# A first block spread over all eight accumulator banks, in an encoder layer on eight cores

## The chip, the cores and the metric

One Trainium2 chip, all eight cores. Each core computes the keys and values of all 2048 positions for itself, and everything else for its own 256 positions. The metric is the device time of the slowest core in microseconds, and lower is better.

## The reference

```python
u = rms_norm(x, norm_mix_g)
q, k, v, bg, cg, hv = split(u @ w_in)              # six parts, 512 wide each
att = diff_attention(q, k, v, lam, rel_bias)       # 4 heads, T5 bias, two softmaxes per head
att = rms_norm(att, subln_g) * (1 - lam_init)
conv = bg * short_conv(cg * hv, conv_w)            # width 3
x = x + concat(att, conv) @ w_out
z = rms_norm(x, norm_ffn_g)
x = x + (silu(z @ w_gate) * (z @ w_up)) @ w_down
return rms_norm(x, final_g)
```

`x` is (1, 2048, 1024) in float32.

## The kernel before

Every float32 operand of a matmul is split into a high part (ACT, a copy to `fp32r`) and a low part (DVE, the difference), and each product is three matmuls (`PASSES`): high by high, high by low, low by high. GpSimd (POOL) sums squares and takes roots and SyncE (SP) issues nearly all DMAs, one after the other in the order written by hand. All waits are on hand-written semaphores.

The sequence is cut into four blocks of 512 positions, the 1024 channels into eight slices (`kt`). For a block, keys take 4 heads x 8 slices x 3 matmuls (`keys_kt`, L1237) and values 4 tiles of 128 positions x 8 slices x 3 (`values_kt`, L1245), each 128 x 512. There are eight accumulator banks: 0 to 3 hold the four heads of the keys, 4 and 5 alternate between value tiles, 6 and 7 take the mean of squares (`stats_of`, L1270), the root spread over the partitions (`spread_of`, L1279) and the chunks of the bias vector (`bias_chunk`, L1260).

The first block is computed while its data arrive. SP issues, slice after slice, `x` (L295), `w_k` (L296) and `w_v` (L299); the gain of the norm (L298) stands third, behind the first `x` and `w_k`. ACT splits `x` (L578) and `w_k` (L579), squares `x` (L583), and splits `w_v` (L585) of each slice. DVE takes `x_lo` (L863), `wk_lo` (L877) and `wv_lo` (L882). PE begins with 16 warm-up products, does the four high products of the keys of slice 0 (L1319), and then goes slice by slice: three passes for four heads, three passes for two of the four value tiles, 18 matmuls in a slice (L1320 to L1331). Value tiles 2 and 3 follow when all slices are there (L1334, L1336), with the five bias chunks between them, and then block 1 (L1339). ACT moves the chunks out of their banks (`keep_bias`, L594). The mean of block 1 waits for all five (`stats_of`, L1265).

Attention then goes over eight units (head, half of the own queries). For a unit, scores are biased (L1021, DVE), exponentials taken (ACT), their reciprocal sum formed (`recip`, L1028, DVE) and the two softmaxes mixed on POOL in two halves, each L503 then L506; PE transposes the result (`turn_group`, L1395), ACT and DVE split it (L688, L1034), and PE multiplies by the values (`mix_values`, L1409). In the last two units PE also begins the projection by `w_out` (`project`, L1434), whose rows are split on ACT (L723) and DVE (`split_w_out`, L1083). SP loads the values of a head in halves (`load_v`) and the rows of `w_out` (`load_w_out`, L367); the last half of the last head's values (L416) stands ahead of the last four rows of `w_out` (L419).

Of the kernel before, what the change touches and what calls it, by code (L numbers as in the profile page):

```python
# [41 lines left out]
V_FIRST = KEY_TILES // 2  # L42
W_OUT_SPLITS = {2: (0,), 3: (1,), 4: (2,), 5: (3,)}
# [38 lines left out]
def build(nc, x_blocks, x_own_t, x_own, norm_mix_g, w_k, w_v, w_own, lambda_q1, lambda_k1, lambda_q2, lambda_k2, subln_g,  # L82
# [5 lines left out]
    with ExitStack() as kept:  # L88
# [56 lines left out]
        k_part = [at(STAGE + 4 * K + 8 * K * n, f"k_{'hi' if n == 0 else 'lo'}", [P, HEADS, BANK], F32R) for n in range(2)]  # L145
        v_part = [at(STAGE + 20 * K + 8 * K * n, f"v_{'hi' if n == 0 else 'lo'}", [P, BLOCKS, ATT], F32R) for n in range(2)]
# [75 lines left out]

        def tile_bank(n):
            return banks[:, TILE_BANKS[n] if n < len(TILE_BANKS) else 4 + n % 4]
# [9 lines left out]
        w_rows_loaded = sems("w_v_w_out_and_w_down_loaded", DOWN_SLOTS)  # L234
        first_squared, first_added = sem("first_squared"), sem("first_added")
# [6 lines left out]
        v_done, v_hi_ready, v_lo_ready = map(sem, ("v_done", "v_hi_ready", "v_lo_ready"))  # L242
        v_pair_stored, V_BEFORE = first_loaded[4:6], 32
# [41 lines left out]
        def _(sp):  # L285
# [254 lines left out]
        def _(act):  # L540
# [68 lines left out]
            def v_hi(b, tt):  # L609
# [6 lines left out]
                nc.scalar.activation(v_part[0][:, tt], v_bank[n % 2], ACT.Copy, scale=rstd_col[:, n:n + 1]).then_inc(v_hi_ready, 1)  # L616
# [238 lines left out]
        def _(dve):  # L855
# [86 lines left out]
            def v_lo(b, tt):  # L942
                n = 4 * b + tt
                dve.wait_ge(v_hi_ready, n + 1)
                nc.vector.scalar_tensor_tensor(v_part[1][:, tt], v_bank[n % 2], rstd_col[:, n:n + 1],
# [8 lines left out]
            v_lo(0, 2)  # L954
            split_x(1, 2)
            v_lo(0, 3)
# [145 lines left out]
            for u in range(UNITS):  # L1102
# [3 lines left out]
                for g in range(GROUPS):  # L1106
# [3 lines left out]
                    if g == 1 and 0 < u < UNITS - 1:  # L1110
# [5 lines left out]
                    elif u + 2 == UNITS and g < GROUPS - 1:  # L1116
                        split_w_out(g + 1)
# [108 lines left out]
        def _(pe):  # L1226
            def keys_kt(b, kt):
# [3 lines left out]
                for h in range(HEADS):  # L1231
                    if kt == 0 and b:
                        pe.wait_ge(k_scaled_ready, HEADS * (b - 1) + h + 1)
                    for n, (w, x) in enumerate(PASSES):
                        if b == 0 and kt == 0 and n == 0:
                            continue
# [5 lines left out]
            def values_kt(b, tt, kt):  # L1242
                n = 4 * b + tt
                for i, (x, w) in enumerate(PASSES):
                    last = nc.tensor.matmul(v_bank[n % 2], x_part[b % 2][x][:, kt, tt * P:(tt + 1) * P], wv[w][:, kt],  # L1245
# [36 lines left out]
            def values_of(b, tt):  # L1282
                n = 4 * b + tt
                if n >= 2:
# [391 lines left out]
```

## Time and profile before

| | us |
|---|---|
| Three runs | 542.16, 542.92, 560.15 |
| Median | 542.92 |
| The profiled execution | 542.5 |
| Its span, first to last instruction, slowest core (core 4) | 540.7 |
| Busy: PE / weight loads / DVE / ACT / POOL | 525.5 / 440.8 / 300.8 / 256.7 / 147.5 |
| Spans of the eight cores | 536.1 to 540.7 |

The span is the profiler's; the execution's own time is 1.8 us longer, and that is the time that the runs are compared by. PE is busy in 97% of the span. Matmuls overlap, so the start of one and the start of the next tell more than the duration given for one.

### The profile page before, as it was taken

How to read it: one execution, taken by the hardware profiler on the slowest of the kernel's cores; microseconds unless marked ns; L12 is line 12 of the kernel's file. 1: busy time of each engine (PE TensorE's matmuls, PEld its weight loads, DVE VectorE, ACT ScalarE, POOL GpSimd, SP SyncE). 2: the span in 40 equal slices, each digit the busy share in tenths (PEclk: the TensorE clock that was granted, in tenths of full speed). 3: DMA queues.
4: the chain of work that ended last, by engine and by line, in shares of the span. 5: the costliest groups of instructions: out<-in, count | busy, mean ns of one | idle time of the engine just before them, and what ended most of it. 6: DMA issues, size and time to landing. Idle time of an engine off the chain costs nothing.

```text
span 540.7 us, 6830 instructions; the slowest of 8 cores (536.1 to 540.7 us)
## 1 busy us (share of the span) xinstructions
PE 525.5 (97%) x2677; PEld 440.8 (82%) x2677; DVE 300.8 (56%) x403; ACT 256.7 (47%) x374; POOL 147.5 (27%) x112
## 2 busy tenths in 40 slices
PE   8799999999999999999999989999999999999995
PEld 7687788888888889999788878788888888888883
DVE  1966805754315354468979956726645545378231
ACT  4765504453113455555687828446344354276121
POOL 0521600527100221558789881220000000000000
PEclk9899999999999999999999999999999999999998
DMA  7990851380619859897978498149445554386111
GB/s 166 251 254 19 235 222 37 118 309 3 156 27 284 318 161 328 237 292 239 316 239 233 122 280 299 76 165 319 176 162 196 221 199 156 155 300 180 65 39 39
DMA packets 42391, 102.67 MB, mean 190 GB/s; under 512 B 4020, under 2 KB 20404, under 8 KB 37684
## 3 DMA queue, kind: packets, MB, share of 16 engines
q1 hardware_dynamic: 42072, 101.72, 58.7%
q10 hardware_dynamic: 288, 0.52, 0.3%
q8 instruction: 21, 0.34, 0.2%
q14 instruction: 10, 0.08, 0.1%
HBM read 84.37 MB, written 17.86 MB: 189 GB/s over the span
## 4 chain that ended last, share of the span: by engine, by line
PE 85%; DVE 4%; issue 4%; ACT 2%; DMA 2%; POOL 2%; SPq 0%; POOLq 0%; DVEq 0%
PE banks L1556 22%; PE banks L1245 16%; PE banks L1237 16%; PE banks L1581 8%; PE banks L1358 8%; PE banks L1384 4%; PE banks L1409 3%; PE banks L1434 2%; DMA wk_raw<-in_w_k 2%; PE banks L1395 2%; DVE exp L1021 1%; PE banks L1565 1%; DVE a_t_lo L1034 1%; ACT exp L680 1%; DVE w_out_lo L1083 1%
## 5 line engine op out<-in xcount | busy, mean ns | idle before, releaser
L1556 PE MATMUL banks<-gate_up_hi,z_t_hi 128*128 128x512 f32 x176 | 70.6, 401 | 0.0
L1556 PE MATMUL banks<-gate_up_hi,z_t_lo 128*128 128x512 f32 x176 | 69.0, 392 | 0.0
L1556 PE MATMUL banks<-gate_up_lo,z_t_hi 128*128 128x512 f32 x176 | 68.8, 391 | 0.0
L1134 DVE TENSOR_TENSOR gate_up_lo<-gate_up_raw,gate_up_hi 128x2048 fp32r<-128x2048 f32 x21 | 48.1, 2291 | 31.1 <-ACT gate_up_hi L781 31.1
L863 DVE SCALAR_TENSOR_TENSOR x_lo<-x_raw,gain,x_hi 128x512 fp32r<-128x512 f32 x32 | 41.7, 1333 | 21.2 <-ACT sq L551 16.0
L1237 PE MATMUL banks<-x_hi,wk_hi 128*128 128x512 f32 x124 | 49.6, 400 | 3.0 <-DVE wk_lo L877 3.0
L534 POOL TENSOR_TENSOR row_rstd<-row_mean,neg_half 128x1 f32<-128x1 f32 x4 | 2.2, 549 | 180.3 <-DVE row_mean L1218 178.1
L1245 PE MATMUL banks<-wv_hi,x_hi 128*128 128x512 f32 x128 | 51.2, 400 | 0.0
L1237 PE MATMUL banks<-x_lo,wk_hi 128*128 128x512 f32 x128 | 50.8, 397 | 0.2 <-DVE x_lo L863 0.2
L1237 PE MATMUL banks<-x_hi,wk_lo 128*128 128x512 f32 x128 | 50.9, 398 | 0.0
L1245 PE MATMUL banks<-wv_lo,x_hi 128*128 128x512 f32 x128 | 50.2, 392 | 0.0
L1245 PE MATMUL banks<-wv_hi,x_lo 128*128 128x512 f32 x128 | 50.2, 392 | 0.0
L781 ACT ACTIVATE gate_up_hi<-gate_up_raw 128x2048 fp32r<-128x2048 f32 x22 | 42.0, 1914 | 9.3 <-DMA gate_up_raw<-in_w_gate_up 9.3
L506 POOL TENSOR_TENSOR exp<-exp,exp 128x1024 f32<-128x1024 f32 x16 | 40.2, 2510 | 1.3
L1556 PEld LDWEIGHTS banks<-gate_up_hi,z_t_lo 128*128 128x128 f32 x176 | 33.0, 188 | 7.3
L1556 PEld LDWEIGHTS banks<-gate_up_lo,z_t_hi 128*128 128x128 f32 x176 | 33.1, 188 | 6.5
L1556 PEld LDWEIGHTS banks<-gate_up_hi,z_t_hi 128*128 128x128 f32 x176 | 33.1, 188 | 6.4
L823 ACT ACTIVATE hid_t_hi<-banks 128x256 fp32r<-128x256 f32 x22 | 8.5, 385 | 61.1 <-PE banks L1565 61.1
L1358 PE MATMUL banks<-xo_hi,w_own_hi 128*128 128x258 f32 x128 | 36.2, 283 | 0.0
L1358 PE MATMUL banks<-xo_lo,w_own_hi 128*128 128x258 f32 x128 | 36.1, 282 | 0.0
L1358 PE MATMUL banks<-xo_hi,w_own_lo 128*128 128x258 f32 x128 | 36.1, 282 | 0.0
L1581 PE MATMUL banks<-w_down_hi,hid_t_hi 128*128 128x512 f32 x88 | 34.7, 395 | 0.0
(166 smaller groups left out, 1210.8 us busy)
## 6 DMA issues: line engine op xcount, KB each, us to landing
gate_up_raw<-in_w_gate_up SPq DMA_DIRECT2D x22, 1024.0 KB, 7.6
w_down_raw<-in_w_down SPq DMA_DIRECT2D x22, 512.0 KB, 5.4
w_own_raw<-in_w_own SPq DMA_DIRECT2D x16, 512.0 KB, 6.8
k_stacked<-k_stacked SPq DMA_DIRECT2D x8, 1024.0 KB, 11.9
x_raw<-in_x_blocks SPq DMA_DIRECT2D x12, 512.0 KB, 7.9
window<-bias_vectors SPq DMA_DIRECT2D x4, 1088.0 KB, 9.6
k_stacked<-k_hi SPq DMA_DIRECT2D x8, 512.0 KB, 5.3
k_stacked<-k_lo SPq DMA_DIRECT2D x8, 512.0 KB, 7.0
```

The costliest lines, as they stand in the source:

```text
L506: nc.gpsimd.tensor_tensor(exp_0[u % 3][:, keys], exp_0[u % 3][:, keys], exp_1[u % 2][:, keys], ALU.add).then_inc(mixed_ready, 1)
L781: nc.scalar.activation(gu[c % 3][0][:, four], gu_raw[c % 3][:, four], ACT.Copy).then_inc(gu_hi_ready, 1)
L863: nc.vector.scalar_tensor_tensor(x_part[b % 2][1][:, kt], x_raw[b % 2][:, kt], gain[:, kt:kt + 1], x_part[b % 2][0][:, kt].bitcast(FP32), ...
L1134: nc.vector.tensor_tensor(gu[c % 3][1][:, four], gu_raw[c % 3][:, four], gu[c % 3][0][:, four].bitcast(FP32), ALU.subtract).then_inc(gu_lo ...
L1237: last = nc.tensor.matmul(k_bank[h], wk[w][:, kt, h * P:(h + 1) * P], x_part[b % 2][x][:, kt], start=(kt == 0 and n == 0), stop=(kt == KT ...
L1245: last = nc.tensor.matmul(v_bank[n % 2], x_part[b % 2][x][:, kt, tt * P:(tt + 1) * P], wv[w][:, kt], start=(kt == 0 and i == 0), stop=(kt ...
L1358: last = nc.tensor.matmul(bank[:, 0:HALO], wo[own_slot(n)][w][:, kt], xo[x][:, kt], start=(kt == 0 and i == 0), stop=(kt == KT - 1 and i = ...
L1384: last = nc.tensor.matmul(scores[piece % 2][:, b * BANK:(b + 1) * BANK], q_st[n][:, c, h, t * P:(t + 1) * P], k_st[h % 2][:, c, half * HAL ...
L1395: last = nc.tensor.transpose(turned[g % 2][:, i], exp_0[u % 3][:, kt * P:(kt + 1) * P], identity[:, :])
L1409: last = nc.tensor.matmul(o_bank[:, 0:OWN], v_head[v][:, kt], a_t[a][:, kt], start=(kt == 0 and n == 0), stop=(kt == KEY_TILES - 1 and n = ...
L1556: last = nc.tensor.matmul(banks[:, idx % 4], z_t[z][:, kt, t * P:(t + 1) * P], gu[c % 3][w][:, kt], start=(kt == 0 and i == 0), stop=(kt = ...
L1581: last = nc.tensor.matmul(banks[:, y_banks[2 * t + half]], hid_t[h][:, f, t * P:(t + 1) * P], wd[slot][w][:, half * BANK:(half + 1) * BANK ...
```

## The change

Three things change.

1. The first block. All eight banks are used: values tiles 0 to 3 go to banks 6, 7, 4, 5 (`value_bank`). For slices 0 to 4 (`SLICED = 5`) PE does the keys and all four value tiles of a slice, 24 matmuls, with the products of two high parts first and those with a low part behind them. Slices 5 to 7 follow bank by bank: values 0 and 1, keys 0 to 3, values 2 and 3. Tiles 0 and 1 are moved out of banks 6 and 7 by ACT (`move_v`) before the mean and the spread use these banks. On DVE `wk_lo` comes ahead of `x_lo`. The gain is issued by ACT, as its first instruction, and no longer by SP. ACT waits for the first `x` alone before it splits it, and for the first `w_k` after that.
2. Bias chunks 2, 3 and 4 are computed inside block 1, after its slices 1, 3 and 5.
3. At the end of attention DVE takes the last reciprocal (`recip(7)`) ahead of `split_group(6, 1)` where it stood behind it, and the rows 2 and 3 of `w_out` are split later; SP loads the last four rows of `w_out` ahead of the last half of the values.

```diff
-                sp.dma_start(wk_raw[:, kt], w_k[:, kt]).then_inc(first_loaded[kt], 16)
-                if kt == 0:
-                    sp.dma_start(gain[:, :], norm_mix_g).then_inc(gain_loaded, 16)
+                sp.dma_start(wk_raw[:, kt], w_k[:, kt]).then_inc(first_loaded[kt] if kt else first_wk_loaded, 16)
...
-            load_v(3, 1)
             sp.wait_ge(scores_ready, 4 * UNITS)
             for n in range(4, KT):
                 load_w_out(n)
+            load_v(3, 1)
...
+            nc.scalar.dma_start(gain[:, :], norm_mix_g).then_inc(gain_loaded, 16)
             act.wait_ge(consts_set, 1)
...
-                act.wait_ge(first_loaded[kt], 32)
+                act.wait_ge(first_loaded[kt], 32 if kt else 16)
                 nc.scalar.activation(x_part[0][0][:, kt], ...)
+                if kt == 0:
+                    act.wait_ge(first_wk_loaded, 16)
...
+            def move_v(n):
+                act.wait_ge(v_done, n + 1)
+                nc.scalar.activation(v_unscaled[:, n], value_bank(n), ACT.Copy).then_inc(v_moved, 1)
+
+            move_v(0)
+            move_v(1)
             split_x(1, 0)
-            keep_row(0)
             v_hi(0, 0)
             v_hi(0, 1)
+            keep_row(0)
             split_k(0)
+            split_x(1, 1)
             keep_bias(0)
             keep_bias(1)
-            split_x(1, 1)
             v_hi(0, 2)
+            v_hi(0, 3)
+            split_x(1, 2)
             keep_bias(2)
-            split_x(1, 2)
-            v_hi(0, 3)
+            split_x(1, 3)
             keep_bias(3)
             keep_bias(4)
-            split_x(1, 3)
...
             for kt in range(KT):
-                if kt:
-                    dve.wait_ge(first_squared, kt + 1)
-                    x_lo(0, kt)
                 dve.wait_ge(wk_hi_ready, kt + 1)
                 nc.vector.tensor_tensor(wk[1][:, kt], ...)
-                if kt == 0:
-                    dve.wait_ge(first_squared, 1)
-                    x_lo(0, 0)
+                dve.wait_ge(first_squared, kt + 1)
+                x_lo(0, kt)
...
-                    if g == 1 and 0 < u < UNITS - 1:
+                    if g == 1 and 0 < u < UNITS - 2:
                         recip(u + 1)
...
-                    elif u + 2 == UNITS and g < GROUPS - 1:
-                        split_w_out(g + 1)
+                    elif u + 2 == UNITS and g == 0:
+                        split_w_out(1)
+                        recip(UNITS - 1)
+                    elif u + 2 == UNITS and g == GROUPS - 1:
+                        split_w_out(2)
+                    elif u + 1 == UNITS and g == 0:
+                        split_w_out(3)
...
+            def first_passes(kt):
+                pe.wait_ge(x_hi_ready, kt + 1)
+                pe.wait_ge(wk_hi_ready, kt + 1)
+                for h in range(HEADS):
+                    nc.tensor.matmul(k_bank[h], wk[0][...], x_part[0][0][:, kt], start=(kt == 0), stop=False)
+                if kt:
+                    pe.wait_ge(wv_hi_ready, kt + 1)
+                    for n in range(4):
+                        nc.tensor.matmul(value_bank(n), x_part[0][0][...], wv[0][:, kt], start=False, stop=False)
+
+            def sliced_keys(kt):
+                pe.wait_ge(wk_lo_ready, kt + 1)
+                ...
+                pe.wait_ge(x_lo_ready, kt + 1)
+                ...
+
+            def sliced_values(kt):
+                for n in range(4):
+                    for i, (x, w) in enumerate(PASSES):
+                        if kt and i == 0:
+                            continue
+                        if n == 0 and w:
+                            pe.wait_ge(wv_lo_ready, kt + 1)
+                        elif n == 0 and i == 0:
+                            pe.wait_ge(wv_hi_ready, kt + 1)
+                        nc.tensor.matmul(value_bank(n), ...)
...
+            for kt in range(SLICED):
+                first_passes(kt)
+                sliced_keys(kt)
+                sliced_values(kt)
+
+            def rest_of_values(tt):
+                for kt in range(SLICED, KT):
+                    pe.wait_ge(x_lo_ready, kt + 1)
+                    pe.wait_ge(wv_lo_ready, kt + 1)
+                    values_kt(0, tt, kt)
...
+            rest_of_values(0)
+            rest_of_values(1)
+            rest_of_keys(0)
+            pe.wait_ge(v_moved, 1)
+            stats_of(0)
+            rest_of_keys(1)
+            pe.wait_ge(v_moved, 2)
+            spread_of(0)
+            rest_of_keys(2)
+            rest_of_keys(3)
             bias_chunk(0)
             bias_chunk(1)
-            values_of(0, 2)
-            bias_chunk(2)
-            values_of(0, 3)
-            bias_chunk(3)
-            bias_chunk(4)
+            rest_of_values(2)
+            rest_of_values(3)
             for b in range(1, BLOCKS):
                 for kt in range(KT):
                     if kt == KT - 2:
                         stats_of(b)
                     keys_kt(b, kt)
+                    if b == 1 and kt in (1, 3, 5):
+                        bias_chunk(2 + kt // 2)
```

## Rows read from the trace of the kernel before

**Rows 1.** Spans and mean granted clock, two of the eight cores.
```profile
core 3: 539.8 us, clock 0.997
...
core 4: 540.7 us, clock 0.993
```

**Rows 2.** Chain that ended last, core 4: start us, us, what.
```profile
16.30 4.41 PE banks L1237 x12
...
26.36 2.72 PE banks L1237 x12
...
41.33 0.79 PE banks L1270 x8
...
43.60 0.54 PE banks L1279 x4
...
48.26 0.66 PE banks L1260 x2
...
54.59 0.42 PE banks L1260
...
60.72 0.54 PE banks L1260 x2
...
61.27 16.99 PE banks L1237 x72
```

**Rows 3.** Busy time by stretch, core 4: stretch, length, engines, PEclk, DMA share, GB/s.
```profile
13.30:16.30 3.00, 0.04 (x2) 0.03 (x1) 2.57 (x3) 1.30 (x3) 1.82 (x1) 1.00 0.89 217
...
17.50:20.90 3.40, 3.40 (x9) 2.66 (x8) 3.18 (x3) 2.92 (x7) 2.25 (x2) 0.50 0.97 271
...
61.20:250.00 188.80, 188.80 (x1011) 162.12 (x1011) 87.45 (x121) 75.53 (x118) 55.07 (x40) 1.00 0.62 194
```

**Rows 4.** Timeline of ACT and DVE, core 4, first slice.
```profile
7.06 0.72 ACT L578 ACTIVATE x_hi<-x_raw,gain 128x512 fp32r<-128x512 f32 x1 [4.83 <-DMA gain<-in_norm_mix_g]
...
10.14 0.63 ACT L585 ACTIVATE wv_hi<-wv_raw 128x512 fp32r<-128x512 f32 x1 [1.31 <-DMA wv_raw<-in_w_v]
...
10.80 0.69 DVE L882 TENSOR_TENSOR wv_lo<-wv_raw,wv_hi 128x512 fp32r<-128x512 f32 x1 [1.03 <-ACT wv_hi L585]
```

**Rows 5.** Issue and landing: SP timeline; landing times of the DMAs of line L296.
```profile
1.64 0.42 SPq L298 DMA_DIRECT2D gain<-in_norm_mix_g  x1
...
DMA to landing us min/median/max: 5.7/8.4/10.1
```

**Rows 6.** Timelines of ACT and PE, core 3.
```profile
9.96 0.63 ACT L585 ACTIVATE wv_hi<-wv_raw 128x512 fp32r<-128x512 f32 x1 [2.00 <-DMA wv_raw<-in_w_v]
...
33.22 0.73 ACT L578 ACTIVATE x_hi<-x_raw,gain 128x512 fp32r<-128x512 f32 x1 [2.04 <-DMA wk_raw<-in_w_k]
...
59.01 0.50 PE L1237 MATMUL banks<-x_hi,wk_hi 128*128 128x512 f32 x1
```

**Rows 7.** Line L594, core 4: ns min/median/max.
```profile
L594 ACT ACTIVATE bias_sb<-banks x5: 356/572/572, 51.8 to 61.8; 4x512 f32<-4x512 f32 x4, 4x256 f32<-4x256 f32 x1
```

**Rows 8.** Timelines of DVE, POOL, PE, SP, end of attention, core 4; last, the chain.
```profile
310.04 2.44 DVE L1083 TENSOR_TENSOR w_out_lo<-w_out_raw,w_out_hi 128x1024 fp32r<-128x1024 f32 x1
...
308.14 3.26 POOL L506 TENSOR_TENSOR exp<-exp,exp 128x1024 f32<-128x1024 f32 x1
...
313.33 2.27 POOL L503 TENSOR_SCALAR exp<-exp,recip,ratio 128x1024 f32<-128x1024 f32 x1 [0.66 <-DVE recip L1028]
...
318.88 1.20 POOL L503 TENSOR_SCALAR exp<-exp,recip,ratio 128x1024 f32<-128x1024 f32 x1
...
L506 POOL TENSOR_TENSOR exp<-exp,exp x5: 2411/2422/3257, 298.2 to 320.2; 128x1024 f32<-128x1024 f32 x5
...
318.94 1.09 PE L1395 MATMUL banks<-identity,exp 128*128 128x128 f32 x8 [1.63 <-POOL exp L506]
...
311.93 6.53 SPq L367 DMA_DIRECT2D w_out_raw<-in_w_out  x4
...
328.53 4.32 PE banks L1409 x36
```

More of the change, by code:

```diff
@@ L42 @@
 V_FIRST = KEY_TILES // 2
+SLICED = 5
 W_OUT_SPLITS = {2: (0,), 3: (1,), 4: (2,), 5: (3,)}
@@ L221, in build, with value_bank @@
         y_banks = (6, 7, 2, 3)
+        def value_bank(n):
+            return banks[:, 6 + n] if n < 2 else v_bank[n % 2]
         def tile_bank(n):
@@ L615, in v_hi @@
                 act.wait_ge(v_done, n + 1)
-                nc.scalar.activation(v_part[0][:, tt], v_bank[n % 2], ACT.Copy, scale=rstd_col[:, n:n + 1]).then_inc(v_hi_ready, 1)
+                source = v_bank[n % 2]
+                if n < 2:
+                    act.wait_ge(v_moved, n + 1)
+                    source = v_unscaled[:, n]
+                nc.scalar.activation(v_part[0][:, tt], source, ACT.Copy, scale=rstd_col[:, n:n + 1]).then_inc(v_hi_ready, 1)
+            def move_v(n):
[3 more added lines that the diff above has]
+            move_v(1)
             split_x(1, 0)
-            keep_row(0)
             v_hi(0, 0)
             v_hi(0, 1)
+            keep_row(0)
             split_k(0)
+            split_x(1, 1)
             keep_bias(0)
             keep_bias(1)
-            split_x(1, 1)
             v_hi(0, 2)
+            v_hi(0, 3)
+            split_x(1, 2)
             keep_bias(2)
-            split_x(1, 2)
-            v_hi(0, 3)
+            split_x(1, 3)
             keep_bias(3)
             keep_bias(4)
-            split_x(1, 3)
             act.wait_ge(lam_summed, 2)
@@ L944, in v_lo @@
                 dve.wait_ge(v_hi_ready, n + 1)
-                nc.vector.scalar_tensor_tensor(v_part[1][:, tt], v_bank[n % 2], rstd_col[:, n:n + 1],
+                source = v_unscaled[:, n] if n < 2 else v_bank[n % 2]
+                nc.vector.scalar_tensor_tensor(v_part[1][:, tt], source, rstd_col[:, n:n + 1],
                                                v_part[0][:, tt].bitcast(FP32), ALU.mult, ALU.subtract).then_inc(v_lo_ready, 1)
@@ L1226, in _, with keys_kt @@
         def _(pe):
-            def keys_kt(b, kt):
+            def first_passes(kt):
+                pe.wait_ge(x_hi_ready, kt + 1)
+                pe.wait_ge(wk_hi_ready, kt + 1)
+                for h in range(HEADS):
+                    nc.tensor.matmul(k_bank[h], wk[0][:, kt, h * P:(h + 1) * P], x_part[0][0][:, kt], start=(kt == 0), stop=False)
+                if kt:
+                    pe.wait_ge(wv_hi_ready, kt + 1)
+                    for n in range(4):
+                        nc.tensor.matmul(value_bank(n), x_part[0][0][:, kt, n * P:(n + 1) * P], wv[0][:, kt], start=False, stop=False)
+            def sliced_keys(kt):
+                pe.wait_ge(wk_lo_ready, kt + 1)
+                for h in range(HEADS):
+                    nc.tensor.matmul(k_bank[h], wk[1][:, kt, h * P:(h + 1) * P], x_part[0][0][:, kt], start=False, stop=False)
+                pe.wait_ge(x_lo_ready, kt + 1)
+                for h in range(HEADS):
+                    nc.tensor.matmul(k_bank[h], wk[0][:, kt, h * P:(h + 1) * P], x_part[0][1][:, kt], start=False, stop=False)
+            def sliced_values(kt):
[7 more added lines that the diff above has]
+                            pe.wait_ge(wv_hi_ready, kt + 1)
+                        nc.tensor.matmul(value_bank(n), x_part[0][x][:, kt, n * P:(n + 1) * P], wv[w][:, kt],
+                                         start=(kt == 0 and i == 0), stop=False)
+            def keys_kt(b, kt, heads=range(HEADS)):
                 pe.wait_ge(x_lo_ready, KT * b + kt + 1)
@@ L1230, in keys_kt @@
                     pe.wait_ge(wk_lo_ready, kt + 1)
-                for h in range(HEADS):
+                for h in heads:
                     if kt == 0 and b:
@@ L1244, in values_kt @@
                 for i, (x, w) in enumerate(PASSES):
-                    last = nc.tensor.matmul(v_bank[n % 2], x_part[b % 2][x][:, kt, tt * P:(tt + 1) * P], wv[w][:, kt],
+                    last = nc.tensor.matmul(value_bank(n), x_part[b % 2][x][:, kt, tt * P:(tt + 1) * P], wv[w][:, kt],
                                             start=(kt == 0 and i == 0), stop=(kt == KT - 1 and i == 2))
@@ L1312, in own_spread_out, with rest_of_keys @@
                 last.then_inc(own_spread, 1)
-            pe.wait_ge(x_hi_ready, 1)
-            pe.wait_ge(wk_hi_ready, 1)
-            for h in range(HEADS):
-                nc.tensor.matmul(k_bank[h], wk[0][:, 0, h * P:(h + 1) * P], x_part[0][0][:, 0], start=True, stop=False)
-            for kt in range(KT):
-                if kt < KT - 1:
-                    keys_kt(0, kt)
-                if kt == KT - 2:
-                    stats_of(0)
-                if kt == KT - 1:
-                    spread_of(0)
-                    pe.wait_ge(x_lo_ready, KT)
-                pe.wait_ge(wv_lo_ready, kt + 1)
-                for tt in range(2):
-                    values_kt(0, tt, kt)
-            keys_kt(0, KT - 1)
+            for kt in range(SLICED):
[6 more added lines that the diff above has]
+                    pe.wait_ge(wv_lo_ready, kt + 1)
+                    values_kt(0, tt, kt)
+            def rest_of_keys(h):
+                for kt in range(SLICED, KT):
+                    keys_kt(0, kt, (h,))
+            rest_of_values(0)
[8 more added lines that the diff above has]
+            rest_of_keys(3)
             bias_chunk(0)
             bias_chunk(1)
-            values_of(0, 2)
-            bias_chunk(2)
-            values_of(0, 3)
-            bias_chunk(3)
-            bias_chunk(4)
+            rest_of_values(2)
+            rest_of_values(3)
             for b in range(1, BLOCKS):
```

12 lines of the change are left out of this document (6 added, 6 removed).

## The prediction

> **What bounds the kernel now.** I read the spans of the cores first, then the chain that ended last, then busy time by stretch, then the timelines of the places that the diff touches. The chain belongs to PE from the first data to the end: its early pieces are almost without a gap, 12 matmuls of the keys in 2.72 us, which is 0.227 us from one start to the next [rows 2], and from 61.2 to 250 us PE has no idle time at all [rows 3]. So a microsecond gained in the first block is handed through to the end, and other engines matter only where PE waits for them. PE waits in two places that this change touches. In slice 0 to slice 1 of the first block PE does nothing from 13.3 to 16.3 us, and then, on core 4, runs at a granted clock of 0.50, which is the 1.2 GHz level, from 17.5 to 20.9 [rows 3]; the twelve matmuls there take 4.41 us instead of 2.72 [rows 2]. And at the end of attention PE stands 1.63 us before `turn_group(7, 0)` because POOL has not finished the mixing [rows 8].
>
> Core 4 is the slowest, core 3 is 0.9 us behind it [rows 1]. They lose their time in different places: core 3 starts block 1 at 59.0, core 4 at 61.3 [rows 2, 6], yet the spans differ by only 0.9, so core 3 loses 1.4 us later, in places that the change leaves alone. I must therefore make the sum for both and take the later.
>
> **First block, the work.** The number of matmuls stays: 96 for keys and 96 for values, at 0.227 each 43.6 us. What changes is how much work a slice offers: 24 matmuls, 5.45 us, instead of 18, 4.1 us, while slices arrive as before. Core 4 takes the first slice's `x` at 7.06 [rows 4] and core 3 the last one's at 33.22 [rows 6], about 26 us for seven intervals, 3.7 each. Against 5.45 us a slice, the data wait for PE from slice 1 on.
>
> **Where it starts.** The last piece of slice 0 is `w_v`. On core 4 ACT takes it at 10.14, DVE at 10.80, 0.69 us long [rows 4]; on core 3 ACT takes it at 9.96 [rows 6]. SP now issues it one place earlier, because the gain (issued at 1.64, 0.42 long, the next issue 0.47 later) is gone from its queue [rows 5]. Transfers are paced by the queue, not by issue alone, so the landing moves by 0 to 0.47; I take 0.24. Core 3: 9.72 at ACT, 10.38 at DVE, 11.07 done, and with 0.15 from one engine's end to the other's start 11.2. By then PE has done the 12 matmuls of the keys and the first value matmul: its keys can start as soon as `w_k` is split, and `w_k` lands at 6.9 at the earliest (1.17 + 5.7, [rows 5]); 12 matmuls are 2.7 us, so they end before 11 in any case. Whether the gain comes earlier is thus hidden behind `w_v`; that ACT issues it, some 0.4 us at the head of its queue, is hidden by the same. The wait of about half a microsecond before 11.2 is all that is left of the 3.0 us stall.
>
> A sentence of the Trainium skill bears on this move (DMA: Bandwidth & Descriptors, "Issuing engines are not separate DMA queues"): transfers from different engines end up on the same 16 DMA engines, and issuing from a second one saves only the issuing time. By it the landing of `w_v` moves by at most 0.47, however small the gain is; no transfer is on ACT's queue at that time in the trace of before, so no row here shows it.
>
> **To the end of the first block.** From 11.2, 11 + 4 x 24 + 72 = 179 matmuls at 0.227 are 40.6 us: 51.8. The mean (0.79), the spread (0.54) and two bias chunks (0.66) stand in between [rows 2]: 53.8. The last slice may come too late: bank 6 asks for its `wv_lo` at 11.2 + 107 x 0.227 + 6 x 0.227 = 36.9. On core 3 its `x` is taken at 33.2; four ACT pieces of 0.6 and a DVE piece of 0.7 give 36.3, and 37.6 if DVE is held up behind POOL once, as `w_out_lo` was for 1.2 us [rows 8]. So 0 to 0.7; I take 0.5: block 1 starts at 54.3 instead of 59.0 on core 3. Core 4 takes `w_v` 0.2 later, and starts block 1 at 54.5 instead of 61.3.
>
> The two new ACT copies (`move_v`, priced like the other 128 x 512 copies, 0.6 us) have cover: bank 6 is complete at about 38, the mean wants it 4 us later, after a tile of values and a head of keys. If ACT were held for those 4 us, PE would wait for the rest; nothing on ACT there is longer than the 2 us copy of the one-hot.
>
> **Block 1.** Three bias chunks move in: 0.42 and 0.54 [rows 2], together 1.0; they cost that before too, but ahead of block 1. New is a wait. Chunk 4 follows slice 5, and right behind it the mean of block 1 wants all chunks moved out, so PE stands while ACT copies chunk 4: 0.36 [rows 7], and about 0.15 for the release on either side: 0.65. Behind the waiting instruction stand all further matmuls of block 1, so it counts in full. Lowest 0.4, highest 1.0 (a 0.57 copy, if chunk 3 is still being moved). SP's store of the bias vector goes 10 us later; what SP does next, the keys of block 1, is later still. Net at the end of block 1: core 3 gains 4.7 - 1.0 - 0.65 = 3.05, core 4 6.8 - 1.65 = 5.15.
>
> **End of attention.** Before, `recip(7)` stands behind `split_group(6, 1)`; POOL waits 0.66 for it and begins its first half at 313.33, with 2.27 us for the first step instead of the 1.20 that the next one takes, and a second step of 2.42 as a rule and up to 3.26 [rows 8]. Now it stands right behind `w_out_lo` of row 1, which ends at 312.48, so 0.5 us earlier, and the splits of rows 2 and 3, which stood beside POOL's two steps, come behind. POOL: 312.75, 1.2, a short piece of DVE between (0.4), 2.4: 316.75. PE is free at 318.94 - 1.63 = 317.31. So the wait of 1.63 goes. But the two splits are not gone. `w_out_lo` of row 1 took 2.44 us while POOL's L506 ran until 311.40, 1.08 of them after that [rows 8]: the one is waiting for the other. Row 3 is now split beside POOL's second half, and either POOL is late for `turn_group(7, 2)` by 0.3 or DVE is late with `split_group(7, 1)` by 0.9. I take 0.5 and count 1.1; ends 0.7 and 1.6.
>
> The Trainium skill states this as a rule (SBUF — State Buffer, "Who interferes with whom"): a DVE instruction with two SBUF inputs and a POOL instruction exclude each other for the whole instruction. It speaks against this part of the change, as without it the whole 1.6 would come; the row of 2.44 us agrees with it.
>
> `w_out` ahead of the last values: SP's four issues took 6.53 us from 311.93, to 318.46 [rows 8]. Now they come first, and the last half of the values stands behind them. Issued even as late as 318.5 and landing after the slowest 10.1 us of [rows 5], the values are there at 328.6. The last 36 products with the values began at 328.53, and the first of them to need that half comes 12 products, a third of the 4.32 us, later, at 330 [rows 8], or 328.9 with the 1.1 gained. `w_out` itself is wanted only after ACT's last split, so I count nothing on either side. If the values were late after all, PE would stand in `mix_values(3, 2)`, 0 to 2 us.
>
> **The sum.** Core 3: 539.8 - 3.05 - 1.1 = 535.6. Core 4: 540.7 - 5.15 - 1.1 = 534.4. Core 3 ends last, with 535.6. The execution's time is 1.8 above the span (542.5 for 540.7), so 537.4. The profiled execution is 0.4 below the median of the three runs. Its own range, with `w_v` 0.24 either way, the last slice 0 to 0.7, the stall at chunk 4, 0.4 to 1.0, and the tail 0.7 to 1.6: 536.0 to 539.0.
>
> **Rivals.**
> - *Fewer losses than I count* (0.15). Core 3's 1.4 us of later losses is not in the program, and the tail gives all of its 1.6. For it: nothing in the diff explains them. Against: they are in this trace. 537.4 - 1.4 - 0.5 = 535.5.
> - *Feed or hand-over keeps the gain* (0.18). Slices come later than before, for instance because ACT's gain competes with the first `x`, or the tail's wait is only moved to `split_group(7, 1)`. For it: transfers are at 0.89 to 0.97 busy in that stretch [rows 3]. Against: only slice 0 and slice 7 have no slack. Tail nothing, first block 1.5 less: 537.4 + 1.1 + 1.5 = 540.0.
> - *The clock, slower than before* (0.04). PE's first matmuls come after a pause, as the stretch at 0.50 on core 4 did after 3 us of idling [rows 3]. If PE ran slices 0 and 1 at 1.2 GHz, a matmul takes about 0.43 instead of 0.227: 48 x 0.2 = 9.6 us, 547.0. It decides from 25 matmuls on, as 5.1 / 0.2 = 25. Against: the pauses before slice 1 are now under 1 us, less than a third of the one there.
> - *It does not do what it says* (0.02): PE takes the slices in order and each wait on a low part comes back, 542.5.
>
> **How the numbers follow.** The forecast has 0.61. Out to the first two rivals the range is 534.8 to 540.8; below and above it lie about 0.1 each. A difference of 2% (10.9 us) is about what a measurement of this kernel tells from no change: faster by that would need 531.6 or less, twice the sum (0.03), slower 553 or more (0.01), within 0.96.
>
> **What would show it.** Right: block 1 starts between 54 and 55 on all four late cores, with no PE gap over 1 us before it and a granted clock of 1.00; PE stands about 0.65 before the mean of block 1; PE's wait before `turn_group(7, 0)` is gone and POOL's L503 takes 1.2. Wrong: a gap before slice 5, 6 or 7; a stretch at 0.50 in the first 20 us; a DVE row of `w_out_lo` of over 2 us followed by a PE wait in unit 7; values landing after 329.

## The result, and the profile after

The changed kernel takes 537.44 us, the median of four runs (537.23, 537.44, 537.44, 560.94), against 542.54 for the kernel before on the same chip (541.97, 542.16, 542.92, 560.15). One run of each lies 3 to 4% above the others and is left out of the comparison. The ratio is 0.9908, 95% interval 0.9886 to 0.9931: 5 us or 0.9% faster, less than the 2% from which on a difference is called one here. The forecast was 537.4.

The spans of the cores, for [rows 1]:

```profile
core 0: 534.0 us, clock 0.995
...
core 3: 534.4 us, clock 0.995
core 4: 534.4 us, clock 0.996
...
core 7: 535.4 us, clock 0.996
```

Core 7 is the slowest now, and not core 3. It was one of the fastest before (536.1).

The chain that ended last, core 7, for [rows 2] (start us, us, what):

```profile
1.65 9.43 DMA wv_raw<-in_w_v
11.10 0.64 ACT wv_hi L593
11.76 0.70 DVE wv_lo L895
12.51 2.79 PE banks L1273 x11
...
43.18 0.79 PE banks L1317 x8
...
55.66 5.60 PE banks L1284 x24
...
73.69 0.33 PE banks L1307
74.04 0.38 ACT bias_sb L602
74.46 1.05 PE banks L1317 x8
...
320.13 9.57 DMA gate_up_raw<-in_w_gate_up
```

Read it from the top. The chain starts with the landing of `w_v` of slice 0, as forecast, but at 11.10 and not at 9.7 to 9.9. From 12.51 to the start of block 1 at 55.66 only PE's own work stands in it: no stall between slices and none for the last one. (The chain lets a piece begin where the one before it ends; by the timeline of PE the first product of block 1 starts at 55.50, and that is the figure to set beside the 59.01 of [rows 6].) Then the new wait: ACT copies chunk 4 (74.04) before the mean of block 1 (74.46). And far down a transfer that no step of the forecast had: the gate and up rows (the rows of `w_gate` and `w_up`), issued at 320.13, 9.57 us under way.

The stretches of [rows 3], on core 7:

```profile
13.30:16.30 3.00, 3.00 (x15) 2.47 (x14) 2.56 (x3) 2.70 (x6) 1.29 (x1) 1.00 0.97 292
17.50:20.90 3.40, 3.40 (x17) 2.81 (x16) 3.40 (x4) 2.29 (x4) 2.19 (x2) 1.00 0.91 257
```

PE is busy through both, at a granted clock of 1.00: the 3 us of idling and the stretch at the 1.2 GHz level are gone.

The end of attention on core 7, timelines of PE, POOL and DVE, for [rows 8]:

```profile
309.88 1.04 PE L1449 MATMUL banks<-identity,exp 128*128 128x128 f32 x8
313.56 1.04 PE L1449 MATMUL banks<-identity,exp 128*128 128x128 f32 x8
...
309.19 1.20 POOL L508 TENSOR_SCALAR exp<-exp,recip,ratio 128x1024 f32<-128x1024 f32 x1
...
315.44 3.21 DVE L1097 TENSOR_TENSOR w_out_lo<-w_out_raw,w_out_hi 128x1024 fp32r<-128x1024 f32 x1
```

`turn_group(7, 0)` (313.56) follows `turn_group(6, 2)` by 3.68 and waits for nothing; POOL's first step takes 1.20 where it took 2.27 beside a DVE split. The collision was not abolished, it moved: `w_out_lo` of row 3 takes 3.21 us there, but no PE row waits for it. On the other cores too the wait before `turn_group(7, 0)` is gone.

PE's work can be cut at the starts of three instructions on its timeline and at the end: the mean of block 1, `turn_group(6, 2)`, `turn_group(7, 0)`. Over the eight cores, from the two traces (us):

| | to the mean of block 1 | to `turn_group(6, 2)` | to `turn_group(7, 0)` | to the end | span |
|---|---|---|---|---|---|
| before, mean of 8 | 75.60 | 235.35 | 5.46 | 222.05 | 538.46 |
| after, mean of 8 | 73.14 | 235.42 | 3.68 | 222.22 | 534.46 |
| before, core 4 | 78.10 | 235.38 | 5.46 | 221.76 | 540.70 |
| after, core 7 | 74.46 | 235.42 | 3.68 | 221.84 | 535.40 |

From slowest core to slowest core the 5.3 us are 3.64 from the first two blocks and 1.78 from the end of attention, the same 1.78 on all eight cores, less 0.12 elsewhere.

### The profile page after: what moved, and what is told of

The parts are those of the page before. It is cut to its first block, busy times and chain, and to the rows that moved or that the text cites. A ratio compares the mean times of both kernels' runs of the same rounds, so it can differ in the third digit from the quotient of the medians.

```text
span 535.4 us, 6854 instructions; the slowest of 8 cores (533.2 to 535.4 us)
## 1 busy us (share of the span) xinstructions
PE 522.9 (98%) x2677; PEld 439.3 (82%) x2677; DVE 304.5 (57%) x403; ACT 258.3 (48%) x376; POOL 144.1 (27%) x112
## 4 chain that ended last, share of the span: by engine, by line
PE 88%; issue 4%; DMA 4%; DVE 2%; ACT 1%; SPq 0%; POOLq 0%; POOL 0%; DVEq 0%
PE banks L1610 23%; PE banks L1284 14%; PE banks L1292 14%; PE banks L1635 8%; PE banks L1412 8%; PE banks L1438 5%; PE banks L1463 4%; PE banks L1488 2%; PE banks L1449 2%; PE banks L1273 2%; DMA gate_up_raw<-in_w_gate_up 2%; DMA wv_raw<-in_w_v 2%; PE banks L1619 1%; PE banks L1262 1%; PE banks L1259 1%
## 5 line engine op out<-in xcount | busy, mean ns | idle before, releaser
L880 DVE SCALAR_TENSOR_TENSOR x_lo<-x_raw,gain,x_hi 128x512 fp32r<-128x512 f32 x32 | 42.8, 1366 | 15.4 <-ACT sq L556 15.3
L1284 PE MATMUL banks<-x_hi,wk_hi 128*128 128x512 f32 x108 | 43.0, 398 | 0.0
L1292 PE MATMUL banks<-wv_hi,x_hi 128*128 128x512 f32 x108 | 42.9, 397 | 0.0
L1284 PE MATMUL banks<-x_hi,wk_lo 128*128 128x512 f32 x108 | 42.4, 393 | 0.0
L1292 PE MATMUL banks<-wv_hi,x_lo 128*128 128x512 f32 x108 | 42.4, 393 | 0.0
L1284 PE MATMUL banks<-x_lo,wk_hi 128*128 128x512 f32 x108 | 42.4, 393 | 0.0
L1292 PE MATMUL banks<-wv_lo,x_hi 128*128 128x512 f32 x108 | 42.4, 392 | 0.0
```

The costliest lines, as they stand in the source:

```text
L880: nc.vector.scalar_tensor_tensor(x_part[b % 2][1][:, kt], x_raw[b % 2][:, kt], gain[:, kt:kt + 1], x_part[b % 2][0][:, kt].bitcast(FP32), ...
L1284: last = nc.tensor.matmul(k_bank[h], wk[w][:, kt, h * P:(h + 1) * P], x_part[b % 2][x][:, kt], start=(kt == 0 and n == 0), stop=(kt == KT ...
L1292: last = nc.tensor.matmul(value_bank(n), x_part[b % 2][x][:, kt, tt * P:(tt + 1) * P], wv[w][:, kt], start=(kt == 0 and i == 0), stop=(kt ...
```

## Experiments

Each was timed in five rounds beside the kernel before; a ratio is to that kernel on the same chip. A ratio's interval is about 0.25% to either side, 1.3 us, so where the question is smaller the trace decides.

### What removed the stall before slice 1: more work in a slice, or the order of its products?

The forecast said the amount. Three kernels take the two apart: e2_two_tiles, e5_plain_passes and e8_two_tiles_plain. For 18 products a slice (e2, e8):

```diff
-SLICED = 5
+SLICED = 7
...
-                    for n in range(4):
+                    for n in range(2):
```

For the order of before in slices 1 and later (e5, e8; in e8 for two tiles):

```diff
-                first_passes(kt)
-                sliced_keys(kt)
-                sliced_values(kt)
+                if kt:
+                    keys_kt(0, kt)
+                    pe.wait_ge(wv_lo_ready, kt + 1)
+                    for tt in range(4):
+                        values_kt(0, tt, kt)
...
```

In the two with 18 products the mean and the spread of block 0 were set between the products of value tiles 2 and 3.

> A slice offers 18 matmuls as before, two value tiles, but with the high by high products first; the other two value tiles follow at the end, with the mean and the spread set between them so that neither waits. Theory A, the prediction's (the amount of work in a slice removes the stall before slice 1): PE stands 1.5 to 3 us between slices 0 and 1 on the late core of each pair, a stretch at clock 0.50 can follow, and the time is 539 to 541. Theory B (the order removes it, as the eight high products of slice 1 need nothing of DVE): slice 0 ends at about 13.8 on a core like the slowest one after the change, the high part of w_k of slice 1 is ready at 13.7, so PE stands 0.5 or less; time 537.4 to 538.0.

> A slice offers 24 matmuls, but slices 1 to 4 in the order of before: three passes for each head, then three for each value tile. Theory A (amount): no stall before slice 1, time 537.4. Theory B (order): slice 0 ends at about 15.1, the low part of x of slice 1 comes at 16.2 on a core like the slowest one, so PE stands 0.8 to 1.2 there, and time 538.2 to 538.8.

> 18 matmuls a slice and the plain order of passes: neither amount nor order. Both theories: the stall before slice 1 is back with 2.3 to 3 us on late cores, at times with a stretch at clock 0.50 behind it; time 540 (539.5 to 541). If the stall of before came from the place of the gain in the queue, or from w_k's low part standing behind x's on DVE, it is not back here, and the time is 537.5.

Ratios: 18 products with the high ones first 0.9906 (0.9888 to 0.9924), 24 in the plain order 0.9910 (0.9887 to 0.9933), both as the changed kernel; 18 in the plain order 0.9969 (0.9954 to 0.9984). PE's first row of slice 1 on the slowest core of each trace, e2 (core 7), e5 (core 2), e8 (core 5, with the two rows behind):

```profile
13.41 1.17 PE L1250 MATMUL banks<-x_hi,wk_hi 128*128 128x512 f32 x4 [0.29 <-ACT wk_hi L587]
```
```profile
16.50 0.50 PE L1284 MATMUL banks<-x_hi,wk_hi 128*128 128x512 f32 x1 [0.83 <-DVE x_lo L880]
```
```profile
16.20 0.80 PE L1284 MATMUL banks<-x_hi,wk_hi 128*128 128x512 f32 x1 [2.21 <-DVE x_lo L880]
16.79 0.63 PE L1284 MATMUL banks<-x_lo,wk_hi 128*128 128x512 f32 x1
17.22 0.63 PE L1284 MATMUL banks<-x_hi,wk_lo 128*128 128x512 f32 x1
```

The brackets tell it: 0.29 behind ACT with the order alone, 0.83 behind DVE's low part of `x` with the amount alone, 2.21 with neither. After the 2.21 the starts of the next products are 0.43 apart in place of 0.23; by stretch on that core the granted clock is 0.50:

```profile
16.40:19.20 2.80, 2.80 (x7) 2.22 (x8) 2.80 (x4) 2.80 (x7) 1.46 (x1) 0.50 1.00 315
```

So each theory is half of it. Either edit alone takes the stall below 1.1 us on every core (at most 0.53 with the order, 1.03 with the amount), and the granted clock is 1.00 on all cores of those two from 13 to 40 us. Four cores of e8 whose gap was 2.2 to 2.9 us, and core 4 with 2.43, have such a stretch; its core 7, with 1.82, and core 0, with 1.03, do not. The place of the gain and DVE's order of the two low parts are kept in e8, and the stall is back all the same: they did not remove it.

### The start: the gain, and what slice 0 competes with

The gain back on SP (e4_gain_on_sp):

```diff
-            nc.scalar.dma_start(gain[:, :], norm_mix_g).then_inc(gain_loaded, 16)
...
+                if kt == 0:
+                    sp.dma_start(gain[:, :], norm_mix_g).then_inc(gain_loaded, 16)
                 sp.dma_start(wv_raw[:, kt], ...)
```

And all else as changed, but slice 1 held back until the first `w_k` has landed (e7_hold_slice_1):

```diff
                 sp.dma_start(wv_raw[:, kt], ...)
+                if kt == 0:
+                    sp.wait_ge(first_wk_loaded, 16)
```

> The gain is issued by SP again, third in its queue, ahead of w_v of slice 0; all else as changed. Theory (the start hangs on w_k and w_v of slice 0, the gain is hidden behind them): ACT's first split of x waits for the gain to 6 or 7 us, and PE's first product of the keys starts 0 to 0.5 later or not at all, w_v lands 0 to 0.5 later; time within 0.5 of the changed kernel. Rival (the gain on its own queue is what starts the block earlier): block 1 starts 1 to 2 us later on late cores and the time is 538.5 to 539.5 where the changed kernel has 537.4.

> SP waits until the first w_k has landed before it issues anything of slice 1; no work is changed. Theory (the transfers of the first slice share the DMA engines and the memory of a pair of cores with those of the next ones, so that w_k and w_v of slice 0 land late on one core of each pair): w_k and w_v of slice 0 land 1 to 3 us earlier on the late cores, PE's first value product comes at 9 to 11 there in place of 11 to 11.8, block 1 starts 0.5 to 1.5 us earlier there, and so ends the kernel. Rival A (each core's own landing is no later for what is queued behind it): slice 0 lands as before. Rival B: slice 1 comes too late, PE stands 1 to 3 us before it, and the time is 1 to 2 us longer, more if the clock falls.

The gain is hidden. With it on SP, ACT takes the first `x` at 6.01 on the mean of the cores, and at 4.81 in the changed kernel, but `w_v` at 8.60 and at 8.64: nothing that counts moved. The Trainium skill (DMA: Bandwidth & Descriptors, "Issuing engines are not separate DMA queues") has it that issuing elsewhere saves only the time of issuing. The two means of `w_v` do not speak against it, but cannot show so small a saving either: they are 0.04 apart, and the other way round, where single cores of one execution lie up to 4 us apart. The time, 0.9923 (0.9899 to 0.9948), cannot be told from the changed kernel's.

What `w_v` of slice 0 does compete with is the slices behind it. With those held back, ACT takes it at 5.8 to 8.5 on the eight cores, and at 7.1 to 11.1 in the changed kernel, so the theory's first half held: in the traces of the ten other kernels and runs that load slice 0 as the changed kernel does, the latest core takes it at 11.1 to 11.7. Its second half did not: on core 1, ACT's first split of `w_v`, and then PE at the last slice (two timelines of e7):

```profile
7.70 0.61 ACT L595 ACTIVATE wv_hi<-wv_raw 128x512 fp32r<-128x512 f32 x1
...
39.50 0.47 PE L1294 MATMUL banks<-wv_hi,x_hi 128*128 128x512 f32 x1 [2.08 <-DVE wv_lo L897]
```

The early start is given back at slice 7, where PE now waits 2.08, and on core 3 PE also waits 1.09 before slice 1; the whole is 0.9939 (0.9912 to 0.9966), no gain. Part of that is the edit's own doing, since the wait of SP holds back every later slice: ACT takes the last `x` at 31.9 on the mean of the cores, and at 29.7 in the changed kernel. But in e4, where nothing is held and core 3 starts at 9.55, the same row has a wait of 1.20 there. The first block now has two bounds within 1 to 2 us of each other, the landing of slice 0 plus 179 products, and the landing of slice 7. What an earlier start would be worth if slice 7 came no later was not tried.

### The wait behind chunk 4

In e3_early_chunks:

```diff
-                    if b == 1 and kt in (1, 3, 5):
+                    if b == 1 and kt in (1, 2, 4):
```

> Bias chunks 2, 3 and 4 follow slices 1, 2 and 4 of block 1 in place of 1, 3 and 5, so that a slice (12 matmuls, 2.7 us) lies between chunk 4 and the mean. Theory (the wait of the mean of block 1 on the copy of chunk 4 is a real loss on the path): the wait of 0.46 before the mean is gone, the time from the start of block 1 to its mean shrinks by 0.4 to 0.5, the span by 0.4 to 0.5. Rival: chunk 3 or 4 now waits for ACT's copy of the chunk before it, and a wait of 0.3 to 1 stands before a chunk in place of the one before the mean; no gain.

PE's mean of block 1 on its core 1:

```profile
74.69 0.95 PE L1317 MATMUL banks<-mean_col,acc 128*128 128x1 f32 x8
```

No bracket: the wait is gone, and no chunk waits either. Block 1 begins at 56.16 there, so 18.54 to the mean, against 18.96 in the changed kernel (55.50 to 74.46); both figures are the same on all eight cores. That is 0.42 gained, as expected. In the time it does not show (0.9910, 0.9889 to 0.9931).

### The end of attention, in four kernels

The third part has two edits, DVE's order and SP's order of loads. With the changed kernel itself run again, all four combinations were measured.

The loads undone (e6_loads_undone, e1_tail_undone):

```diff
+            load_v(3, 1)
             sp.wait_ge(scores_ready, 4 * UNITS)
             for n in range(4, KT):
                 load_w_out(n)
-            load_v(3, 1)
```

DVE's order undone (e9_dve_order_undone, e1_tail_undone):

```diff
-                    if g == 1 and 0 < u < UNITS - 2:
+                    if g == 1 and 0 < u < UNITS - 1:
                         recip(u + 1)
...
-                    elif u + 2 == UNITS and g == 0:
-                        split_w_out(1)
-                        recip(UNITS - 1)
-                    elif u + 2 == UNITS and g == GROUPS - 1:
-                        split_w_out(2)
-                    elif u + 1 == UNITS and g == 0:
-                        split_w_out(3)
+                    elif u + 2 == UNITS and g < GROUPS - 1:
+                        split_w_out(g + 1)
```

> Everything of the change is kept but its third part: at the end of attention DVE's order and SP's loads are those of before. Theory (the tail gives 1.8 us of the 5.3): the start of turn_group(7, 0) comes 5.4 to 5.5 us after that of turn_group(6, 2) again, in place of 3.68, with a wait of POOL of about 1.6; ACT no longer waits for the gate and up rows; the time is 539.0 (538.6 to 539.4). Rival (what PE gains at turn_group(7, 0) is lost again to the later loads and to row 3 of w_out): 537.4, within 0.3 of the changed kernel. Second rival (the tail hides more than that): 540 or more.

> Only SP's order at the end of attention is that of before: the last half of the values ahead of the last four rows of w_out; DVE's new order stays. Theory (the order of loads pays nothing; what it costs is ACT's wait for the gate and up rows, off the path): turn_group(7, 0) follows turn_group(6, 2) by 3.68 as in the changed kernel, PE gets no wait on values or w_out, the time is within 0.3 of the changed kernel. Rival (w_out ahead of the values is what lets DVE and POOL go earlier): the distance is 4.5 or more and the time 0.8 to 1.8 longer.

> Of the third part only DVE's order is that of before; SP's new order (w_out ahead of the last values) stays. Theory, formed after the run in which only the loads were undone (there 70-end, from turn_group(7, 0) to the end, grew from 221.8 to 224.6 and 225.4 on some cores, with gate and up rows landing 11.6 after their issue in place of 9.6): the two edits belong together, DVE's gives 1.8 us at turn_group(7, 0) and the loads' order keeps the transfers from taking it back. Then here the wait of POOL of 1.63 is back, 62-70 is 5.45, but from turn_group(7, 0) to the end it is 221.7 to 221.9 on all cores, as there is more time for the transfers; time 539 to 539.7. Rival (the loads' order alone is worth its gain also without DVE's): time 538.4 or less, with shorter stretches elsewhere.

> The changed kernel itself, unedited, beside the two others: 537.4 within 0.7, as the base that they are compared with. From turn_group(7, 0) to the end 221.6 to 222.9 over its cores, as in its first trace; a value of 224 or more on a late core would say that the loss seen where the loads were undone is not theirs but comes and goes.

| | ratio | to `turn_group(7, 0)` | from there to the end, by core |
|---|---|---|---|
| both edits (e11) | 0.9909 (0.9889 to 0.9928) | 3.68 | 221.47 to 222.53, core 4 224.91 |
| DVE's order alone (e6) | 0.9940 (0.9917 to 0.9963) | 3.68 | 221.41 to 222.85, cores 3, 5, 7 224.60 to 225.37 |
| loads alone (e9) | 0.9927 (0.9899 to 0.9956) | 5.45 to 5.49 | 221.78 to 222.44 |
| neither (e1) | 0.9928 (0.9904 to 0.9951) | 5.45 to 5.48 | 221.78 to 222.49 |

PE's wait for POOL is back on every core wherever DVE's order is undone, at 1.61 to 1.65 us, so that edit does what it says. On core 7 of e9:

```profile
315.73 1.09 PE L1444 MATMUL banks<-identity,exp 128*128 128x128 f32 x8 [1.62 <-POOL exp L511]
```

Two things came out otherwise than expected there: two cores of e9 need 222.10 and 222.44 to the end where I had said 221.9 at most, and ACT still waits 1.1 us for the gate and up rows on core 6 of e1.

But with the loads undone the gain is lost again behind attention, on three cores of e6. My expectation for e6 missed: I had expected the loads' order to pay nothing. That is read from the traces; the ratios of e6 and e11 overlap and do not show it. On core 3 of e6, timelines of SP, ACT and PE:

```profile
320.15 8.11 SPq L431 DMA_DIRECT2D gate_up_raw<-in_w_gate_up  x4
...
331.79 1.91 ACT L798 ACTIVATE gate_up_hi<-gate_up_raw 128x2048 fp32r<-128x2048 f32 x1 [2.26 <-DMA gate_up_raw<-in_w_gate_up]
334.86 1.91 ACT L798 ACTIVATE gate_up_hi<-gate_up_raw 128x2048 fp32r<-128x2048 f32 x1 [1.15 <-DMA gate_up_raw<-in_w_gate_up]
336.68 0.40 ACT L716 ACTIVATE mixed_hi<-att_m 128x256 fp32r<-128x256 f32 x1
...
337.68 0.47 PE L1488 MATMUL banks<-w_out_hi,mixed_hi 128*128 128x512 f32 x1 [2.67 <-DVE mixed_lo L1092]
```

The gate and up rows are issued 6.57 us after `turn_group(7, 0)` in this kernel as in the changed one, but land 11.6 after their issue. ACT's two splits of them stand ahead of the split of the last mixed head in ACT's program, so that head, and PE, wait for a transfer that they do not need. Then PE, having stood 2.67, runs at the lower level for a while (granted 0.50 from 338.9 to 342.1), which makes 2.67 into 3.5.

Why the loads' order matters is seen in SP's program: `load_v` waits until PE is done with the half of the values before, and with the values first the four rows of `w_out` stand behind that wait. Their issue on core 7 of the changed kernel, 9.14 us before `turn_group(7, 0)`, and on core 3 of e6, 5.23 us before it:

```profile
304.42 7.43 SPq L372 DMA_DIRECT2D w_out_raw<-in_w_out  x4
```
```profile
308.35 8.69 SPq L372 DMA_DIRECT2D w_out_raw<-in_w_out  x4
```

But the loss is not the old loads' alone. I had set down for e11 that 224 or more on a late core would say that it comes and goes, and core 4 of e11 has 224.91, with a wait of 2.24 on the same row; core 3 of e4, which has the new loads as well, has 224.61 with a wait of 2.00. With both edits of the end of attention and the rows of `x` where the change has them that makes 2 cores of the 64 in eight traces, against 3 of 8 with the loads undone: the new order makes the loss rarer, and does not end it.

Which part of the queue ahead of the rows is it? The own rows of `x`, 1 MB, are issued ahead of them and wanted only at 337. Two last kernels move that transfer behind the first chunk:

```diff
             sp.wait_ge(bias_added, 4 * UNITS)
-            sp.dma_start(rows[:, :, :], x_own).then_inc(rows_loaded, 16)
             sp.wait_ge(group_turned, GROUPS * UNITS)
             sp.wait_ge(conv_lo_ready, CONV_GROUPS)
             load_gate_up(0)
+            sp.dma_start(rows[:, :, :], x_own).then_inc(rows_loaded, 16)
```

> The kernel in which only SP's loads were undone (values ahead of w_out), with one edit: the own rows of x are issued behind the first gate and up chunk, not ahead of it. Theory (the loss of up to 3.5 us after attention there is the queue ahead of the gate and up rows, of which the 1 MB of own rows is a part): the first split of gate and up comes within 8.5 of the issue on late cores in place of 11.6, from turn_group(7, 0) to the end it is below 222.5 on every core, and the time is 537.5 to 538.5, as the changed kernel's on such a chip. Rival (the late w_out itself is what holds DVE and ACT, whatever stands ahead of gate and up): 224 or more again on two or three cores, and 539.5 to 541.

> Two edits to the changed kernel: bias chunks after slices 1, 2 and 4 of block 1, and SP issues the own rows of x (1 MB, wanted at 337) behind the first gate and up chunk, not ahead of it. Theory (after attention the path is the landing of the gate and up rows, behind which ACT's split of the mixed head stands): ACT's first split of gate and up waits less (0 to 0.8 in place of 1.6), PE's wait on the mixed head's low part is 0.18 on all cores, 221.7 to 221.9 from turn_group(7, 0) to the end on every core; with 0.43 from the chunks the time is 536.4 to 537.2. Rival: the rows now come too late for DVE's addition at 337, or push the second gate and up chunk, and PE waits 0.5 to 3 there; 538 or more.

With it e6's loads cost nothing: e12 has 0.9901 (0.9878 to 0.9924), its compared runs 537.76 to 538.92 where e6, on another chip, had 539.05 to 541.42. From `turn_group(7, 0)` to the end it takes 221.69 to 222.71 (the expectation said below 222.5; core 2 missed that). On its slowest core, 5, ACT finds the rows landed (issue 320.58, first split 328.40, no wait), and PE the mixed head:

```profile
328.40 3.92 ACT L798 ACTIVATE gate_up_hi<-gate_up_raw 128x2048 fp32r<-128x2048 f32 x2
...
335.94 0.47 PE L1488 MATMUL banks<-w_out_hi,mixed_hi 128*128 128x512 f32 x1 [0.18 <-DVE mixed_lo L1092]
```

That wait is 0.18 or 0.19 on all eight cores, in e12 and in e10, against up to 2.24 in the changed kernel beside it. e10, the changed kernel with this edit and the earlier chunks, comes to 0.9899 (0.9873 to 0.9924), 537.16 at best. It is the lowest ratio of all, but the changed kernel's 0.9909 lies inside its interval, so it is better by the trace and not shown better by the time; 536.4 to 537.2 was too hopeful, and so was 221.9 as the most from `turn_group(7, 0)` to the end (222.28 on core 6).

The changed kernel itself, in e11, took 537.78 to 539.60 on that chip, where I had expected 537.4 within 0.7; the kernel before was slower there as well, and the ratio is that of the first measurement. Its slowest core, core 1, lost its time at the start. There ACT took the first `x` at 8.85, PE's first product of the keys came after a wait of 2.25, and the granted clock was then 0.50; its mean of block 1 starts at 76.92, 2.5 us behind core 7's of the first trace:

```profile
10.46 1.72 PE L1250 MATMUL banks<-x_hi,wk_hi 128*128 128x512 f32 x4 [2.25 <-ACT wk_hi L587]
...
10.90:14.20 3.30, 3.30 (x10) 2.55 (x9) 2.75 (x5) 3.01 (x6) 0.71 (x1) 0.50 1.01 361
```

## Why the prediction was right, and where its steps were not

The forecast of 537.4 was met, but by terms that missed in both directions: that it was met to 0.1 us is luck. The forecast for the slowest core, stretch by stretch (its terms applied to core 3 of the trace before), and core 7 after:

| | forecast | measured | off by |
|---|---|---|---|
| block 1 begins | 54.3 | 55.50 | +1.20 |
| from there to its mean | 18.55 | 18.96 | +0.41 |
| to `turn_group(6, 2)` | 235.73 | 235.42 | -0.31 |
| to `turn_group(7, 0)` | 4.35 | 3.68 | -0.67 |
| to the end | 222.71 | 221.84 | -0.87 |
| span | 535.6 | 535.4 | -0.2 |

- **Where it starts.** The mechanism held: `w_v` of slice 0 gates the start, and the gain is hidden. The size did not: 11.10 on core 7 against 9.72. By the sign that I had set, a start of block 1 between 54 and 55 on all four late cores, core 4 (54.87) passes, core 1 (53.99) just misses it, and cores 2 and 7 (55.09 and 55.50) are late. I took one execution's landing on two cores as those cores' own. One core of each pair (0 and 1, 2 and 3, and so on) gets its first slice later than the other, but which one, and by how much, changes from run to run (by 0.6 to 3.7 us in the trace after): `w_v` comes at 10.30, 9.96, 10.14 and 9.97 on cores 0, 3, 4 and 6 before, and on cores 1, 2, 4 and 7 at 7.72, 10.67, 9.23 and 11.10 after.
- **No stall from slice 1 on.** Right, as was the full clock behind it in the trace after. The reason given, more work in a slice, is half: the order of the products removes the stall as well by itself.
- **The last slice, 0.5.** Nothing on core 7, since it started late; the same bound costs 0.9 and 1.2 us on two cores of e4, and 1.1 to 2.1 on three of e7, where the slices are held. From 12.51 to block 1 it is 43.15 by the chain, where the terms without that stall give 42.6: 179 products at 0.227 and 2.0 for the mean, the spread and two chunks. The products took 0.23 to 0.24 in the last stretches.
- **Block 1.** The wait cost 0.42 where I took 0.65 (18.96 less the 18.54 of e3), and the three chunks 1.64 where I took 1.0 (the 18.54 of e3, without a wait, less the 16.90 of before).
- **End of attention.** 1.78 on every core where I counted 1.1. The rule of the Trainium skill (SBUF — State Buffer, "Who interferes with whom"), that a two-input DVE instruction and a POOL instruction exclude each other, agrees with the 3.21 us of `w_out_lo` of row 3, beside POOL's second step, and with the 1.20 of POOL's first step once no split of `w_out` stands beside it. My error was to charge that collision to PE: DVE's and POOL's next results were still early.
- **`w_out` ahead of the values, nothing.** Failed, by the traces. I looked only for who waits for the values and for `w_out`, and not for what the same queue carries next. Without the earlier loads, three cores of e6 need 224.60 to 225.37 from `turn_group(7, 0)` to the end where its others need 221.41 to 222.85, and DVE's edit is worth nothing that the time shows (e6 0.9940, e1 0.9928).
- **Core 3 ends last, with its 1.4 us of later losses.** Failed. Of that, core 3 lost 0.4 in the middle and 0.9 after attention before. The first is gone after (235.31); a loss of 1.0 after attention is there again (222.88), but core 3 now starts early and is no longer the one that counts, and core 7, which is, has 221.84.

The first block's misses added 1.6 us, and the later ones took 1.9 off again. Of the rivals, the loss of the tail by the hand-over of a wait came nearest to something real: it happens, in e6, but through a transfer that I had not named. The rival of the slower clock is real too, on one core of e11, at a smaller price than the 9.6 us that I gave it: 2.9 us at most (76.92 to the mean of block 1, against 74.05 on core 2 of the first trace, where ACT took `w_v` as late), its late keys included.

## What to carry to other kernels

Where cores are fed in pairs, as here, take a start-up term from the later core of every pair and from more than one run, not from the core that happens to be slowest in the one trace. When a wait is removed, follow each queue past the edited instructions to the next transfer that something in order waits for: here a 1 MB load wanted 20 us later, issued ahead of a more urgent one, could take back the 1.8 us gained. Two edits that look like alternatives (more work in a slice, high products first) can each be enough, so undo them one at a time before giving either the credit.

## What the hardware showed that I had not expected

The sharing within a pair is lopsided at the start: from 1 to 11 us core 6 moved 236 GB/s and core 7 132 after the change, and 146 and 233 before. The two sums, 368 and 379, are nearly the same; only the sides are exchanged. Not every pair is like that: cores 4 and 5 moved 180 and 178 after the change, and 151 and 233 before.

The granted clock fell to 0.50, the 1.2 GHz level, around waits of PE of 2.0 to 3.0 us: on three cores before (2.55 to 2.96), five of e8 (2.18 to 2.90), three of e6 (2.03 to 2.67), two of e4 (2.00 and 2.07) and two of e11 (2.24 and 2.25). After attention the loss is then about a microsecond more than the wait. But it is not the length alone that decides: beside 2.63 and 2.72 on cores 0 and 3 before the change, and 2.08 on core 1 of e7, the clock stays at 1.00. What else does was not tried.
